# Hybrid decoder trunk on one core: router stage reordered around the first gather, attention's last transposes inside a projection unit, GLA's rows ahead of attention's

### What does this kernel compute?

```python
def moe(x, router_w, router_bias, w_gate, w_up, w_down, sh_gate, sh_up, sh_down):
    scores = jax.nn.sigmoid(xf @ router_w)
    sel = scores + router_bias              # best 4 of 8 groups kept, then top 8 experts of a token
    ...
    g = g / g.sum(-1, keepdims=True) * ROUTED_SCALE
    ...
    hb = jax.nn.silu(xb @ w_gate[e]) * (xb @ w_up[e])      # xb: the tokens routed to expert e
    yb = (hb @ w_down[e]) * gate
    ...
    shared = (jax.nn.silu(xf @ sh_gate) * (xf @ sh_up)) @ sh_down
    return acc + shared

def reference(...):
    for l in range(DEPTH):
        y = token_mixer(x, ...)             # mLSTM | Mamba-2 SSD | dilated attention | GLA, then @ w_out
        x = layer_norm(ALPHA * x + y, ...)
        x = layer_norm(ALPHA * x + moe(x, ...), ...)
```

### What does the change do?

- Attention's transposes of heads 2 and 3 are issued inside unit 11, before its k = 2 and k = 4, and no longer between units 10 and 11. GLA's rows (`rows_of(ps[0], ...)`) are issued before attention's rows.
- Router stage, TensorE: the transposes of the shared hidden rows are split by token tile (`hidden_columns`); tile 0's comes ahead of the rank products, tile 1's after the first two quarters of the shared down product. The third quarter comes after the first gather, the fourth is split in two halves inside pair 0. The register load of the number of rounds stands between the two halves of the gather.
- VectorE: the rank follows the second hidden tile at once, then the gather map of octet 0; the counts, the normalised gates, and the scatter map (`scatter_map`, split from `selection`) come after it, among the copies of the gathered banks. The sums that open the accumulator (`start_sum`) come later, the last two in pair 0.
- ScalarE: the copies of the hidden columns are split by tile, and the register load stands after the copies of the gather.

```diff
-                10: [lambda: at_transposes(2), ssm_columns, lambda: at_transposes(3)],
+                10: [ssm_columns],
+            INSIDE = {(11, 2): lambda: at_transposes(2), (11, 4): lambda: at_transposes(3)}
...
+                pe.wait_ge(proj_read, 13)
+                rows_of(ps[0], PT, gv)
                 pe.wait_ge(proj_read, 14)
                 pe.wait_ge(at_trc, H)
...                                            # attention's rows
-                rows_of(ps[0], PT, gv)
...
-        SHARED_BANK = (4, 5, 6, 3)
+        SHARED_BANK = (4, 6, 5, 1)
...                                            # TensorE, router stage
                 shared_gate_up(1)
+                hidden_columns(0)
                 pe.wait_ge(mask_ready, 1)
...                                            # rank products
-                pe.wait_ge(sh_hid, 2)
-                for t in range(NT):
-                    for k in range(2):
-                        mm = pe.transpose(ps[7][:, k * T + t * P:k * T + (t + 1) * P], ...)
-                mm.then_inc(sht_done, 1)
                 pe.wait_ge(sht_read, 1)
                 for q in range(2):
                     shared_down(q)
+                hidden_columns(1)
+                pe.wait_ge(x_split, 2)
+                pe.wait_ge(S.sel_ready, 1)
+                gather(0, range(4))
                 pe.wait_ge(rounds_ready, 1)
                 last = pe.value_load(last_octet[0:1, 0:1], ...)
-                pe.wait_ge(x_split, 2)
+                gather(0, range(4, KD))
+                pe.wait_ge(sht_read, 2)
                 shared_down(2)
-                pe.wait_ge(S.sel_ready, 1)
-                gather(0, range(KD))
                 transposed_map(0, 0)
-                shared_down(3)
...                                            # TensorE, pair 0
+                    else:
+                        shared_down(3, (0,))
                     pe.wait_ge(S.h_done, g + 2)
...                                            # transposes of the hidden rows
+                    else:
+                        shared_down(3, (1,))
...
-                        pe.wait_ge(S.acc_done, ACC0)
+                        pe.wait_ge(S.acc_done, ACC0 - 3)
...                                            # VectorE, router stage
                 shared_hidden(1)
-                link(mul(G, SC, Mk))           # and four more operations on the gates
                 dve.wait_ge(rank_done, 1)
                 link(dve.scalar_tensor_tensor(rank, rk, 1.0, Mk, ALU.add, ALU.mult))
                 link(dve.tensor_scalar(rank, rank, -1.0, None, ALU.add))
+                gather_map(0)
...                                            # counts, rounds_ready
+                link(mul(G, SC, Mk))           # and the four others
+                gathered_bank(0, 1)
...                                            # Gs: five operations
-                selection(0)                   # gather map and scatter map
-                for q in range(3):
-                    start_sum(q)
-                for k in range(1, KD, 2):
-                    gathered_bank(0, k)
-                map_columns(0, 0)
-                start_sum(3)
+                gathered_bank(0, 3)
+                scatter_map(0)
+                gathered_bank(0, 5)
+                start_sum(0)
+                gathered_bank(0, 7)
+                start_sum(1)
+                map_columns(0, 0)
...                                            # VectorE, pair 0, after Hh
+                        start_sum(2)
+                        start_sum(3)
...                                            # ScalarE
-                act.wait_ge(sht_done, 1)
-                copy(shT, ps[7].rearrange("p (k t) -> p k t", k=2)).then_inc(sht_read, 1)
+                hidden_read(0)
+                hidden_read(1)
```

More of the change, by code:

```diff
@@ L81 @@
     norm2_loaded rms_in rms_out sel_ready sel16_ready selg_ready rank_next gathered xg_act xg_dve silu_done h_done ht_tr
-    ht_done st_tr st_done dn_half ys_hi ys_lo sc_done acc_done
+    ht_done st_tr st_done dn_half ys_hi ys_lo sc_done acc_done sho_done
     ''')
@@ L248, in hybrid_kernel @@
         t8 = view(misc, r0 + 672, NT, 8)
-        Mk = view(misc, r0 + 688, NT, EXPERTS)
-        gs = view(misc, r0 + 816, NT)
-        cnt = view(misc, r0 + 818, 2)
+        Mk = view(misc, 4384, NT, EXPERTS)
+        gs = view(misc, 4512, NT)
+        cnt = view(misc, 4514, 2)
         shh = view(misc, 3872, NT, F)
@@ L386, in hybrid_kernel @@
         sht_read = msem("sht_read")
-        sho_done = msem("sho_done")
         dve_own = sem("dve_own")
@@ L757, in _ @@
                             for k in range(KD):
+                                if (u, k) in INSIDE:
+                                    INSIDE[u, k]()
                                 mm = pe.matmul(bank, XT3[:, k, h * P:(h + 1) * P], w[:, k, :],
@@ L822, in shared_gate_up, with shared_down @@
                     mm.then_inc(sh_done, 1)
-                def shared_down(q):
+                def shared_down(q, ks=range(2)):
                     t, n = q // 2, q % 2
-                    for k in range(2):
+                    for k in ks:
                         mm = pe.matmul(ps[SHARED_BANK[q]], shT[:, k, t * P:(t + 1) * P],
                                        sh_d[:, k, n * 512:(n + 1) * 512], start=(k == 0), stop=(k == 1))
-                    mm.then_inc(sho_done, 1)
+                    if k == 1:
+                        mm.then_inc(S.sho_done, 1)
                 pe.wait_ge(x1_ready, 1)
@@ L846, in _, with hidden_columns @@
                 mm.then_inc(rt_done, 1)
+                def hidden_columns(t):
+                    pe.wait_ge(sh_hid, t + 1)
+                    for k in range(2):
+                        mm = pe.transpose(ps[7][:, k * T + t * P:k * T + (t + 1) * P],
+                                          shh[:, t, :].rearrange("p (f k) -> p k f", k=2)[:, k, :], ident)
+                    mm.then_inc(sht_done, 1)
                 shared_gate_up(1)
+                hidden_columns(0)
                 pe.wait_ge(mask_ready, 1)
@@ L855, in _ @@
                           start=False, stop=True).then_inc(rank_done, 1)
-                pe.wait_ge(sh_hid, 2)
-                for t in range(NT):
-                    for k in range(2):
-                        mm = pe.transpose(ps[7][:, k * T + t * P:k * T + (t + 1) * P],
-                                          shh[:, t, :].rearrange("p (f k) -> p k f", k=2)[:, k, :], ident)
-                mm.then_inc(sht_done, 1)
                 pe.wait_ge(sht_read, 1)
@@ L903, in transposed_map @@
                     mm.then_inc(S.st_tr, 1)
+                pe.sem_inc(S.ht_tr, 1)
+                pe.sem_inc(S.sc_done, 4)
+                pe.wait_ge(x_split, 2)
+                pe.wait_ge(S.sel_ready, 1)
+                gather(0, range(4))
                 pe.wait_ge(rounds_ready, 1)
@@ L907, in _ @@
                 octets = last + 1
-                pe.sem_inc(S.ht_tr, 1)
-                pe.sem_inc(S.sc_done, 4)
-                pe.wait_ge(x_split, 2)
+                gather(0, range(4, KD))
+                pe.wait_ge(sht_read, 2)
                 shared_down(2)
-                pe.wait_ge(S.sel_ready, 1)
-                gather(0, range(KD))
                 transposed_map(0, 0)
-                shared_down(3)
                 def pair(o, p, opening=False, final=False):
@@ L1191, in _, with hidden_read, gathered_bank @@
                                ACT.Sigmoid).then_inc(score_sig, 1)
+                def hidden_read(t):
+                    act.wait_ge(sht_done, t + 1)
+                    copy(shT[:, :, t * P:(t + 1) * P],
+                         ps[7].rearrange("p (k t) -> p k t", k=2)[:, :, t * P:(t + 1) * P]).then_inc(sht_read, 1)
                 gate_of(1)
-                act.wait_ge(sht_done, 1)
-                copy(shT, ps[7].rearrange("p (k t) -> p k t", k=2)).then_inc(sht_read, 1)
+                hidden_read(0)
+                hidden_read(1)
+                def gathered_bank(o, k):
+                    act.wait_ge(S.gathered, 8 * o + k + 1)
+                    copy(XG[k], ps[1]).then_inc(S.xg_act, 1)
+                gathered_bank(0, 0)
+                gathered_bank(0, 2)
+                act.sem_inc(S.ht_done, 1)
+                gathered_bank(0, 4)
+                gathered_bank(0, 6)
+                act.activation(spare, ones[:, 0:1], ACT.Silu)
                 act.wait_ge(rounds_ready, 1)
@@ L1197, in _ @@
                 octets = last + 1
-                def gathered_bank(o, k):
-                    act.wait_ge(S.gathered, 8 * o + k + 1)
-                    copy(XG[k], ps[1]).then_inc(S.xg_act, 1)
[L1203 to L1207, removed]
-                    gathered_bank(0, k)
                 def pair(o, p, opening=False, final=False):
@@ L1634, in _ @@
                 shared_hidden(1)
-                link(mul(G, SC, Mk))
[L1636 to L1639, removed]
                 dve.wait_ge(rank_done, 1)
```

(43 more changed lines are left out.)

### What does the profiler show before the change?

The page is one execution under the profiler, slowest core; times in us unless marked ns, Lnnn a source line. Parts: engine busy times, 40 slices in busy tenths (PEclk is TensorE's granted clock), DMA queues, the critical chain, the costliest instruction groups (busy, mean ns, idle before and its releaser), DMA issues.

```text
span 1347.2 us, 17648 instructions
## 1 busy us (share of the span) xinstructions
PE 1314.3 (98%) x6157; PEld 637.3 (47%) x6158; DVE 614.4 (46%) x1354; ACT 290.3 (22%) x556; POOL 0.2 (0%) x4
## 2 busy tenths in 40 slices
PE   8999989999999999999999999899999999999996
PEld 7645543444434443444386455434434443444432
DVE  3456654334434444344464666433434344344435
ACT  3333211111111111111242342211111111111112
POOL 0000000000000000000000000000000000000000
PEclk9999999999999999999999999999999999999998
DMA  6733829999999999999747337499999999999994
GB/s 249 296 118 156 320 76 408 408 414 414 414 413 413 414 415 413 413 414 414 295 166 299 126 122 292 154 407 413 413 413 413 415 414 413 414 413 415 413 412 180
DMA packets 95900, 457.46 MB, mean 340 GB/s; under 512 B 6240, under 2 KB 6640, under 8 KB 76272
## 3 DMA queue, kind: packets, MB, share of 16 engines
q1 hardware_dynamic: 95248, 454.76, 84.3%
q10 hardware_dynamic: 608, 2.11, 0.4%
HBM read 455.79 MB, written 1.06 MB: 339 GB/s over the span
## 4 chain that ended last, share of the span: by engine, by line
PE 90%; DMA 4%; DVE 4%; ACT 1%; issue 1%; SPq 0%; DVEq 0%
PE ps L931 31%; PE ps L874 9%; PE ps L966 8%; PE psA L966 8%; PE psA L890 7%; PE ps L758 6%; PE ps L754 4%; PE psA L799 4%; DMA wbuf<-in_exp_w_up 3%; PE psA L820 2%; PE ps L890 2%; PE psA L946 2%; PE ps L714 1%; DMA stage<-in_w_in 1%; PE psA L899 1%
## 5 line engine op out<-in xcount | busy, mean ns | idle before, releaser
L931 PE MATMUL ps<-wbuf,XT 128*64 128x512 f32 x1024 | 230.7, 592 | 1.0 <-DMA wbuf<-in_exp_w_up 1.0
L931 PE MATMUL ps<-wbuf,misc 128*64 128x512 f32 x1024 | 230.7, 592 | 0.0
L1723 DVE SCALAR_TENSOR_TENSOR misc<-misc,ps 128x256 f32<-128x256 f32 x64 | 30.8, 481 | 379.0 <-ACT misc L1215 379.0
L931 PEld LDWEIGHTS ps<-wbuf,XT 128*64 128x64 f32 x1024 | 73.4, 137 | 147.7 <-issue 144.2
L931 PEld LDWEIGHTS ps<-wbuf,misc 128*64 128x64 f32 x1024 | 73.4, 137 | 146.5 <-issue 146.5
L874 PE MATMUL ps<-SelR,X 128*128 128x512 f32 x512 | 129.6, 405 | 1.5 <-DVE misc L1687 0.9
L1265 DVE TENSOR_TENSOR ACC<-ACC,psA 128x512 f32<-128x512 f32 x189 | 123.6, 681 | 1.4 <-DVE shift L1768 0.2
L966 PE MATMUL ps<-wbuf,misc 128*64 128x512 f32 x512 | 124.0, 605 | 0.0
L966 PE MATMUL psA<-wbuf,misc 128*64 128x512 f32 x512 | 120.7, 592 | 0.0
L890 PE MATMUL psA<-Y,SelT 128*128 128x512 f32 x384 | 116.6, 412 | 0.2 <-DVEq L1783 0.2
L1215 ACT ACTIVATE misc<-ps 128x256 f32<-128x256 f32 x64 | 24.6, 385 | 410.2 <-PE ps L931 410.2
(11 more groups left out here) (284 smaller groups left out, 1125.7 us busy)
## 6 DMA issues: line engine op xcount, KB each, us to landing
wbuf<-in_exp_w_gate SPq DMA_DIRECT2D x128, 1024.0 KB, 15.2
wbuf<-in_exp_w_up SPq DMA_DIRECT2D x128, 1024.0 KB, 18.3
wbuf<-in_exp_w_down SPq DMA_DIRECT2D x64, 2048.0 KB, 16.5
stage<-in_w_in SPq DMA_DIRECT2D x12, 2048.0 KB, 8.3
stage<-in_w_out SPq DMA_DIRECT2D x8, 1024.0 KB, 6.7
rowp<-in_rows SPq DMA_DIRECT2D x4, 1024.0 KB, 7.4
stage<-in_w_in SPq DMA_DIRECT2D x2, 1024.0 KB, 5.9
rowp<-decay_rows ACTq DMA_DIRECT2D x4, 512.0 KB, 9.6
```

The lines of the kernel that those rows point to most:

```text
L931: mm = pe.matmul(ps[0][64 * e:64 * e + CAP, :], XG[k][:, CAP * (2 * p + e):CAP * (2 * p + e + 1)], wgu[b][:, e, :, k, :], start=(k == 0), ...
L1723: dve.scalar_tensor_tensor(Hh, HS, gslot, ps[0][:, F:2 * F], ALU.mult, ALU.mult)\
```

### How fast was the old version?

| What | Value |
|---|---|
| Time, median of 3 runs | 1349.73 us |
| Profiled execution, its time / its span | 1348.95 us / 1347.2 us |
| TensorE busy (matmul) | 1314.3 us, 98% of the span |
| VectorE / ScalarE busy | 614.4 us (46%) / 290.3 us (22%) |
| Mean granted TensorE clock | 0.995 of full |
| TensorE waits before L768 (attention's rows) for ScalarE | 1.5 us in 2 waits |
| DMA share and rate, 178.0 to 198.7 us (router stage, layer 0) | 0.20, 84 GB/s |
| DMA share and rate, 300 to 400 us (expert stage, layer 0) | 1.02, 414 GB/s |
| Granted clock, 842 to 862 us (router stage, layer 1) | 0.91 |
| Expert stage of layer 0, first gate product (L931) to last down product (L966) | 195.22 to 666.28 us |

### What happened to the run time?

Change in run time: -1.0%.

The changed kernel takes 1334.97 us (median of 4 runs, 1333.68 to 1335.83) against 1349.22 us (4 runs, 1348.33 to 1350.34) for the kernel before: 14.3 us less, ratio 0.9895, interval 0.9882 to 0.9908. The forecast was 1340.0 us, 1337 to 1344: the direction was right, the size fell outside the range.

A forecast was written before the change was run, and what follows sets the result against it. The prediction took TensorE, busy for 98% of the span, to bound both changed stages. Its terms, 3.5 + 0.8 + 3.2 + 2.4 = 9.9 us saved, gave 1340.0 us, between 1337.0 and 1344.0.

The forecast's parts named there:

- the sum: Whole kernel: attention's transposes 3.5, GLA's rows 0.8, router stage 3.2 in layer 0 and 2.4 in layer 1: 9.9 us.
- allowances for waits: Waits expected to remain, router stage: 0.5 us for ScalarE's copy, about 0.8 in the gather, perhaps 0.3 for register load.
- That TensorE bounds, and that an earlier pair 0 carries through: Both changed stages: TensorE, busy 98% of the span, sets the time; an earlier pair 0 carries to the layer's end.
- Attention's transposes, whose waits were to give their 3.5 us: Mixers: transposes moved inside unit 11 no longer wait for VectorE, 1.75 us a layer, 3.5 us in both.
- GLA's rows ahead of attention's, 0.8 us: Mixers: GLA's rows fill most of the 0.7 us wait before attention's rows, 0.4 us a layer.
- a wait of the state-space rows: Mixers: with GLA's rows first, the SSM rows may then wait a little; the net gain was put at 0.4 us a layer.
- The router stage of layer 0, 3.2 us: Router stage, layer 0: shorter waits at shared transposes, down products and gather, plus down quarter moved into pair 0: 3.2 us.
- 1.4 us forecast for moving it: Router stage: the last down quarter, 1.96 us, falls into pair 0's waits of 1.00 and 0.5 us: net gain 1.4 us.
- The router stage of layer 1, 2.4 us: Router stage, layer 1: no gather waits there, but a lower clock expected to persist: 2.4 us gained.
- a lower clock, which I expect to persist: Router stage, layer 1: the clock, lower there before the change, stays lower after it; the gain there is 2.4 us.
- The slower case, 1352 us: Gather: VectorE holds each odd bank over 1 us; attention's late copy delays output projection: 6 us a layer lost; slower 0.02.

The follow-up runs named there:

- the mixers' part alone: The kernel before with only attention's last transposes moved inside unit 11 and GLA's rows issued first: 1343.04 us against 1348.87 us.
- the router part alone: The changed kernel with the moves of attention's transposes and GLA's rows undone: 1341.13 us, ratio 0.9942 to the kernel before.

### Why the time fell by 14.3 us where 9.9 us were forecast

**The main cause.** TensorE was busy nearly all the time, in order, and was held up at small waits for VectorE and ScalarE in the mixers, the router stage and pair 0. The change puts other products of TensorE into those waits, or lets VectorE do first what TensorE needs first. In the trace, 14 us of the gain stand on TensorE as starts that moved: 4.4 us at attention's transposes, 1.5 us at attention's rows, 8.3 us between the end of the shared gate and up products and pair 1. With the mixers' part alone the kernel was 5.8 us faster, with the router part alone 7.7 us. Undone one at a time in the changed kernel, the down quarter that had moved into pair 0 cost 3.6 us, the gather map behind the gates 2.5 us, the joined hidden columns 3.4 us (1.6 us in the fastest run, against the changed kernel's median).

**Where the surplus over the forecast came from.** Measured by starts, from the start of one product of TensorE to the start of a later one in both kernels, the changed stretches gave 14.1 us where the sum had 9.9 us. Of these 4.2 us, 1.4 us are waits that were priced at their idle rows (0.9 us at attention's transposes, 0.5 us in the router stage of layer 0), some 1.2 us are allowances for waits that came out smaller or not at all, and 1.6 us lie in the router stage of layer 1, where a lower clock was expected to stay and did not.

**That TensorE bounds, and that an earlier pair 0 carries through.** Right. In layer 0 pair 1 starts 6.8 us earlier, and the layer's last down product ends 6.8 us earlier (659.5 us in place of 666.3 us). Part of the second layer's gain was given back: 0.8 us of wait for weights at the last pair in place of 0.3 us.

**Attention's transposes, whose waits were to give their 3.5 us.** Right in mechanism, too small: start to start it is 2.11 and 2.27 us a layer. The idle rows before them held 1.67 and 1.84 us; the other 0.4 us a layer stood in the busy time of the products around two waits. The step that failed here, and again in the router stage of layer 0, is that the sum took each wait at its idle row. The row of TensorE before a wait ends at a modelled end, 0.16 us after the point at which the next product would have started in a stream (0.59 us against 0.43 us), and behind a wait the second product starts 0.53 us after the first in place of 0.43 us. With 48 waits added, each for TensorE's own last product, the kernel took 15.9 us more, 0.33 us a wait, of which the records called 0.06 us idle and 0.26 us busy. The change took away 12 of 16 waits for other engines, and TensorE's busy time fell by 3.6 us with the same products. Of that, 1.7 us is the clock of the router stage of layer 1 (twelve down products in 7.11 us, against 5.42 us in layer 0); the other 1.9 us is 0.16 us for each of the 12. The Trainium skill, "Perfetto Trace Analysis", section "Tensor Engine Instruction (MATMUL, LD_WEIGHTS)", says that the end of a TensorE record is an estimate from the size of the instruction, "a model, not a measurement"; the 0.59 us records of products that start every 0.43 us agree.

**GLA's rows ahead of attention's, 0.8 us.** 1.5 us measured, the whole idle row of 0.75 us a layer. I kept 0.3 us a layer for a wait of the state-space rows; the trace after shows none in its list of waits, only some 0.15 us between starts.

**The router stage of layer 0, 3.2 us.** 4.26 us. The allowances were too large: 1.6 us (0.5 at the down products, 0.8 in the gather, 0.3 for the register load), where the idle rows after the change hold 1.15 us. The register load cost nothing: the gather products ran on around it. Putting the fourth quarter back ahead of pair 0 cost 1.60 us in this stage, against 1.4 us forecast for moving it. The idle rows of the stage account for 3.75 us of the 4.26 us; the other 0.5 us was booked as busy, and that it is the end of four waits fewer is argued from the added waits, not measured by itself. By starts, 2.7 us were won ahead of the gather, 1.6 us by the fourth quarter, and nothing within the gather, which took 8.94 us before and 9.03 us after.

**The router stage of layer 1, 2.4 us.** 4.01 us; here the step "a lower clock, which I expect to persist" failed. The 2.4 us was also not added up from terms: those of layer 0 without the gather's, 1.45 and 1.4 us, make 2.85 us. Before, the clock fell in this stage (granted share 0.66 from 845 to 850 us, thus partly at 1.2 GHz), and the twelve down products took 7.11 us against 5.42 us. That slow stretch covered the gather's waits, so layer 1 took as long as layer 0 (32.6 and 32.8 us) by another route. After the change the clock is 1.00 throughout the stage. In the traces the fall goes with the order of the router stage: it came there with the mixers' part alone and not with the router part alone, and with the hidden columns joined again (waits of 0.92 and 0.69 us) it came in both layers of the profiled run. The clock is not what made the kernel faster, though. In layer 0, where it never fell, the gain is still 1.1 us over the forecast. And six of the twenty runs of the kernel before that stand beside the experiments show a granted clock of 0.997 over the whole run, as the changed kernel does; they took 1347.4 to 1349.2 us, 13 us more than the changed kernel all the same. What triggers the fall was not isolated; the rows show that TensorE was idle for 1.93 of the 2.98 us before the down products, but it was so in layer 0 too, where the clock stayed at 1.00 in that kernel.

**The slower case, 1352 us, in which VectorE's map work would hold each odd bank of the gather for over a microsecond.** It did not come. VectorE's gate and map work between its copies does hold bank 5, for 0.8 us of idle time a layer, and bank 7 by 0.2 us between starts; both are small beside what was won elsewhere.

### What carries over to other kernels?

On a saturated TensorE, price a wait by the starts on both sides of it, not by the idle row between. Beyond its row a wait cost 0.26 us where TensorE waited for its own product in a stream, 0.2 us at attention's transposes and 0.16 us where the gather map came late, but only 0.06 us in pair 0, and nothing at attention's rows. Fill a short wait with a product that is needed anyway and is no larger than the hole (the one of 1.0 us took two products without any loss, the one of 0.48 us overflowed by 0.2 us), and let the engine that serves TensorE do first what the next product waits for, with its bookkeeping in the time that it waits itself. Where a lower clock hides behind a cluster of waits, count its removal with theirs.

### What did the runs show of the hardware?

A wait of TensorE for its own last product costs 0.32 to 0.33 us in a stream of 128x512 float32 products, and only 0.06 us of it is recorded as idle. A small cluster of waits (0.92 and 0.69 us within 2.7 us, in which TensorE had little else) was followed by a granted clock of about 0.78 over the 7.6 us that hold both, thus partly at 1.2 GHz; with one wait of 0.38 us there the clock stayed at 1.00 in each of the five profiled runs, in one of them (with the gather map behind the gates) even with a wait of 1.17 us four microseconds behind it. The Trainium skill, "TensorE: Matmul & The Clock Gate", section "What's actually happening", ties the clock to how busy TensorE has been and calls the point at which it changes variable from run to run. The four runs of the kernel with the joined columns fit: they took 1336.55 to 1341.85 us at granted clocks of 0.997 to 0.994 over the whole run, against 1337.24 to 1337.68 us at 0.996 to 0.997 with the late gather map. Only one of the four has a trace.
